# RWKV-7 decoder layer: the recurrence's inverse, folding and transposed tensors in batches of two units, projection steps in twos

### Which function is being tuned?

```python
def wkv_scan(r, w, k, v, a, b, s0):
    """S_t = S_{t-1} diag(w_t) + (S_{t-1} a_t) b_t^T + v_t k_t^T ; y_t = S_t r_t."""
    def step(s, inp):
        r_t, w_t, k_t, v_t, a_t, b_t = inp
        sa = jnp.einsum('nhvk,nhk->nhv', s, a_t)
        s = s * w_t[:, :, None, :] + sa[..., None] * b_t[:, :, None, :] + v_t[..., None] * k_t[:, :, None, :]
        return s, jnp.einsum('nhvk,nhk->nhv', s, r_t)
    s_T, ys = lax.scan(step, s0.astype(jnp.float32), xs)

# rwkv_branch: z = rmsnorm(x) @ w_in; r, k, v, xw, xa, xg = split of the token-shifted z
    logw = -jax.nn.softplus(-(decay_w0 + jnp.tanh(xw) @ decay_w2)) - 0.5
    decay = jnp.exp(-jnp.exp(logw))
    a = jax.nn.sigmoid(aaa_a0 + xa @ aaa_a2)
    kk = normalised heads of k * k_k;  k = k * (1 + (a - 1) * k_a)
    y, s_T = wkv_scan(r_h, w_h, k_h, v_h, -kk, kk * a_h, wkv0)
    out = (group_norm(y) + bonus) * g
```

### What does the change do?

The units are joined in 12 groups of two. The products of the inverse's levels (y, w, last_y, last_t), the transposed removals and values, the key-value products and the folding (zed, emm, enn) are each issued once for a group, 11 or 12 chunks wide, where they were issued once for a unit, 5 or 6 wide; VectorE's level operations are also twice as wide and half as many. SLOT is replaced by two lists, EVEN and ODD, that alternate. The 16 projection steps of a slot stand in twos, and in 11 of the 16 twos of an EVEN and an ODD slot a hop stands between the two steps. The chain of a group runs one stage later: the inverse of units 2d and 2d+1 is in slots 2d and 2d+1, their folding and hops are in slots 2d+2 and 2d+3 (3 hops in the even one, up to 9 in the odd one). The loop has two slots more at its end. The output product is now two separate sums, which VectorE adds. To make room, six preparation tensors lie where the first piece of the trunk's w_mix was prefetched, and that transfer is issued late in the recurrence.

```diff
+GC = 2 * UC
...
 FILLS = 16
-SLOT = ["weights", "decay", ("fill", 0), "grams", "squares",
-        ("fill", 1), "matrix", "zed",
-        ("fill", 2), "zed_out", ("y", 0), "rate",
-        ("fill", 3), "x0", "emm", "sums", ("y", 1),
-        ("fill", 4), "emm_out", "centre", "key_rate", "enn", ("w", 1), "enn_out",
-        ("fill", 5), ("y", 2), "hop",
-        ("fill", 6), "ksum", "keys", ("w", 2),
-        ("fill", 7), "var", "norms", ("y", 3), "hop",
-        ("fill", 8), "evac_k", "turned_keys", "decays", ("w", 3),
-        ("fill", 9), "keys_out", ("products", "k"), ("y", 4), "hop",
-        ("fill", 10), ("w", 4), "turned",
-        ("fill", 11), "key_rates", "cut_k", "removal", "turned_out", "bonus", "last_y", "hop",
-        ("fill", 12), ("products", "b"), "low_k", "spread", "akv",
-        ("fill", 13), "akv_out", "gate", "receptance", "last_t", "hop",
-        ("fill", 14), "hop",
-        ("fill", 15), "evac_r", "evac_v", "output", "cut_v"]
+EVEN = ["decay", ("fill", 0), ("fill", 1), "squares", "zed", "zed_out",
+        ("fill", 2), "centre", ("fill", 3), ("grams", 0), ("matrix", 0), "rate", "sums",
+        ("fill", 4), ("fill", 5), "emm", "ksum", "emm_out", "key_rate",
+        ("fill", 6), "var", ("fill", 7), ("grams", 1), "enn", ("matrix", 1), "enn_out", "keys", "norms",
+        ("fill", 8), "evac_k", ("fill", 9), ("y", 0), "turned", "x0", "turned_out", "decays", "keys_out",
+        ("fill", 10), "hop", ("fill", 11), ("y", 1), ("turned_keys", 0), ("keys_back", 0), "removal",
+        ("fill", 12), "hop", ("fill", 13), ("w", 1), ("turned_keys", 1), ("products", "k"), ("keys_back", 1), "key_rates", "bonus", "cut_k", "gate",
+        ("fill", 14), "hop", ("fill", 15), ("y", 2), ("products", "b"), "low_k", "receptance",
+        "evac_r", "evac_v", "cut_v"]
+ODD = ["decay", ("fill", 0), "hop", ("fill", 1), ("w", 2), "values", "squares", "values_out",
+       ("fill", 2), "hop", ("fill", 3), ("y", 3), "rate", "sums",
+       ("fill", 4), "hop", ("fill", 5), ("w", 3), "akv", ("output", 0), "key_rate", "akv_out",
+       ("fill", 6), "hop", ("fill", 7), ("y", 4), "ksum", "keys", "norms",
+       ("fill", 8), "evac_k", "hop", ("fill", 9), ("w", 4), "decays", "spread",
+       ("fill", 10), "hop", ("fill", 11), "last_y", "removal", ("products", "k"),
+       ("fill", 12), "hop", ("fill", 13), "last_t", "key_rates", "bonus", "cut_k", "low_k",
+       ("fill", 14), "hop", ("fill", 15), ("products", "b"), "receptance",
+       "hop", ("output", 1), "evac_r", "evac_v", "cut_v"]
 
 
...
+        sg, cs, pp, av, kn, km = (two(n, at) for n, at in zip(("sg", "cs", "pp", "av", "kn", "km"), weights_at[3:]))
...
-        GA, KB, AT, SV = matrix_at, [sb(f"KB{s}", UC, 2, C) for s in range(2)], [sb(f"AT{s}", UC, C) for s in range(2)], [sb(f"SV{s}", UC, 2, C) for s in range(2)]
...
+        GA, KB, AT, SV = matrix_at, sb("KB", GC, 2, C), sb("AT", GC, C), sb("SV", GC, 2, C)
...
+        Gs, X, XQ, across = sb("Gs", GC, Q), sb("X", GC, Q), sb("XQ", GC, Q), sb("across", GC, Q)
...
-        YQ, WQ = (bank(2)[:, i * UC * Q:(i + 1) * UC * Q].rearrange("p (c t) -> p c t", c=UC) for i in range(2))
-        FOLD, FOWN = bank(3)[:, 0:UW].rearrange("p (c t) -> p c t", c=UC), bank(3)[:, TAILP:TAILP + OT]
-        HOP = bank(4)[:, UW:UW + HD]
-        N = bank(4)[:, 0:UW].rearrange("p (c t) -> p c t", c=UC)
+        TK = G
+        YQ, WQ = (bank(i)[:, 0:GC * Q].rearrange("p (c t) -> p c t", c=GC) for i in (2, 4))
+        FOLD, FOWN = [bank(i)[:, 0:UW].rearrange("p (c t) -> p c t", c=UC) for i in (3, 4)], [bank(i)[:, TAILP:TAILP + OT] for i in (3, 4)]
+        HOP = bank(3)[:, 0:HD]
         ahead = {"k": bank(5), "v": bank(6), "r": bank(5)}
         ahead_of = lambda z, w: ahead[z]
...
+                    if name == "hop":
+                        u, c = 2 * (s // 2) - 2 + hop // UC, hop % UC
+                        if "hop" in steps and valid(u) and c < chunks_of(u):
+                            steps["hop"](u, c)
                         hop += 1
-                        continue
...
-                for dst, src, loaded in prefetch:
-                    sp.dma_start(dst, src).then_inc(loaded, 16)
...
+                        pool_p.wait(sp, ("b1", UNITS - 2))
+                        vec_p.wait(sp, ("a", UNITS - 2))
+                        act_p.wait(sp, ("pi", UNITS - 2))
+                        for dst, src, loaded in prefetch:
+                            sp.dma_start(dst, src).then_inc(loaded, 16)
...
+                def level_g(d, i):
+
+                    pe_i.wait(vec, (f"y{i}", d))
+                    vec_i.done((f"g{i}", d), nc.vector.tensor_tensor(gr(Gs, d), gr(YQ, d), over_group(level[:, i, :], d), ALU.mult))
...
+                def level_x(d, i):
+                    pe_i.wait(vec, (f"w{i}", d))
+                    vec_i.done((f"x{i}", d), nc.vector.tensor_tensor(gr(X, d), gr(WQ, d), gr(X, d), ALU.add))
+                    transposed(d, i)
...
+                def output(s, i):
+                    u = 2 * (s // 2) - 2 + i
+                    if valid_post(u):
+                        pe_c.wait(vec, ("y", u))
+                        vec_f.wait(vec, ("n", group(u)))
+                        after(vec, pe_o, "centre", u - QUNITS)
+                        vec_c.done(("yb", u), nc.vector.tensor_tensor(yb[:, :], FOWN[0], y1[:, :], ALU.add))
...
+                def each(d, out, stationary, moving):
+
+                    for c in range(group_chunks(d)):
                         for g, r in enumerate(blocks):
                             last = nc.tensor.matmul(out[r, c, :], stationary(r, c, g % 2), moving(r, c), start=True, stop=True)
                     return last
...
+                def level_y(d, i):
...
+                        vec_i.wait(pe, (f"x{i - 1}", d))
+                    pe_i.done((f"y{i}", d), each(d, YQ, lambda r, c, a: GA[r, r.start // HD, c, Q * a:Q * a + Q], lambda r, c: X[r, c, :] if i else ident4[r, :]))
...
+                def level_w(d, i):
+                    vec_i.wait(pe, (f"g{i}", d))
+                    vec_i.wait(pe, (f"xq{i - 1}", d))
+                    if i == 1 and d:
+                        vec_f.wait(pe, ("n", d - 1))
+                    pe_i.done((f"w{i}", d), each(d, WQ, lambda r, c, a: XQ[r, c, :], lambda r, c: Gs[r, c, :]))
...
+                def solve(d):
+                    act_i.wait(pe, ("last_t", d))
+                    vec_i.wait(pe, ("last_t", d))
+                    if d:
+                        vec_c.wait(pe, ("yb", 2 * d - 1) if tail(2 * d - 1) else ("s", chunks_of(2 * d - 1) - 1, 2 * d - 1))
+                    for u in members(d):
+                        for c in range(chunks_of(u)):
                             for h in range(2):
-                                last = nc.tensor.matmul(FOWN[half[h], own_at(c)], XI[s][half[h], c, :], RB[half[h], own_at(c)], start=True, stop=True)
-                    pe_f.done(("z", u), last)
-
-                def transitions(u):
-                    s = u % 2
-                    act_f.wait(pe, folded(u))
...
+                def additions(d):
+                    vec_f.wait(pe, ("m", d))
+                    act_i.wait(pe, ("akv", d))
+                    for u in members(d):
+                        for c in range(chunks_of(u)):
+                            for h in range(2):
+                                last = nc.tensor.matmul(FOLD[u % 2][half[h], c, :], at(KB, u)[:, c, h, :], at(SV, u)[:, c, h, :], start=True, stop=True)
+                        if tail(u):
+                            for c in own_chunks:
+                                for h in range(2):
+                                    last = nc.tensor.matmul(FOWN[u % 2][half[h], own_at(c)], at(SV, u)[:, c, h, :], HR[h][:, own_at(c)], start=True, stop=True)
+                    pe_f.done(("n", d), last)
...
-                    vec_f.wait(pe, ("n", u))
-                    vec_f.wait(pe, ("m1", u))
-                    if c:
-                        vec_c.wait(pe, ("s", c - 1, u))
+                    vec_f.wait(pe, ("n", group(u)))
+                    if c or u:
+                        vec_c.wait(pe, ("s", c - 1, u) if c else ("s", chunks_of(u - 1) - 1, u - 1))
+                    if valid_post(u - 1) and u % 2:
+                        vec_c.wait(pe, ("yb", u - 1))
                     if tail(u) and c == TAILC:
                         pe.wait_ge(s0_in[pair(u) % 2], 16 * (pair(u) // 2) + 16)
-                    pe_c.done(("s", c, u), nc.tensor.matmul(HOP, MT[:, c, :, :], state_at(u, c), start=True, stop=True))
...
+                def output(s, i):
+                    u = 2 * (s // 2) - 2 + i
                     if not valid_post(u):
                         return
...
                     for c in own_chunks:
                         for h in range(2):
-                            nc.tensor.matmul(FOWN[half[h], own_at(c)], SV[u % 2][:, c, h, :], HR[h][:, own_at(c)], start=True, stop=False)
-                        for h in range(2):
```

(62 more changed lines are left out.)

439 lines of the change are left out of this document (214 added, 225 removed).

### What does the profiler show before the change?

How to read it: one execution, slowest core, us unless ns; L and a number is a source line. 1 busy time by engine, 2 the same in 40 slices (tenths; PEclk the granted TensorE clock), 3 DMA queues, 4 the chain that set the end, 5 groups by cost and what they waited for, 6 DMA issues and landing times. The chain is left out here.

```text
span 1195.1 us, 44338 instructions; the slowest of 8 cores (1175.1 to 1195.1 us)
## 1 busy us (share of the span) xinstructions
PE 1091.1 (91%) x20178; PEld 925.0 (77%) x20178; DVE 484.0 (41%) x1176; ACT 482.4 (40%) x976; POOL 234.4 (20%) x210
## 2 busy tenths in 40 slices
PE   5499988879999999999899999899999998899997
PEld 3399975677777777777777777777777897899997
DVE  0701006335546546546445545546544432211003
ACT  4421115345445545545445445455444423131004
POOL 0611210022223232232222222222222200000000
PEclk9599999999999999999999999999998898899999
DMA  7051220040101001001001001000004302999930
GB/s 234 1 185 71 71 98 36 1 132 17 44 3 59 4 3 60 3 4 59 3 4 43 20 3 48 15 3 25 3 3 152 138 4 79 337 346 349 342 150 19
DMA packets 15538, 94.75 MB, mean 79 GB/s; under 512 B 3036, under 2 KB 6888, under 8 KB 8440
## 3 DMA queue, kind: packets, MB, share of 16 engines
q1 hardware_dynamic: 15352, 91.91, 22.6%
HBM read 90.00 MB, written 1.90 MB: 77 GB/s over the span
## 5 line engine op out<-in xcount | busy, mean ns | idle before, releaser
L106 PE MATMUL psum<-h_high,rwkv_w_high_k 128*128 128x384 f32 (+1 forms) x192 | 79.5, 414 | 7.8 <-DVE rwkv_w_low_k L968 5.5
L1047 DVE TENSOR_TENSOR rwkv_Gs<-psum,cst_sb 128x192 f32<-128x192 f32 (+1 forms) x120 | 41.5, 346 | 86.8 <-PE psum L1269 86.1
L106 PE MATMUL psum<-h_high,rwkv_w_high_v 128*128 128x384 f32 (+1 forms) x192 | 76.4, 398 | 0.0
L1269 PEld LDWEIGHTS psum<-rwkv_X,x 32*32 32x32 f32 x4352 | 47.0, 106 | 35.4 <-DVE rwkv_X L1061 28.1
L1269 PE MATMUL psum<-rwkv_X,x 32*32 32x32 f32 x4352 | 57.9, 195 | 17.3 <-DVE rwkv_X L1061 17.2
L751 POOL TENSOR_TENSOR rwkv_pp<-rwkv_cs,rwkv_sg 128x384 f32<-128x384 f32 x16 | 16.0, 1000 | 277.3 <-DVE rwkv_cs L997 277.3
L1269 PEld LDWEIGHTS psum<-rwkv_Gs,rwkv_XQ 32*32 32x32 f32 x4352 | 47.7, 107 | 26.1 <-issue 15.9
L1269 PE MATMUL psum<-rwkv_Gs,rwkv_XQ 32*32 32x32 f32 x4352 | 59.0, 196 | 6.8 <-DVE rwkv_Gs L1047 3.5
L106 PEld LDWEIGHTS psum<-h_high,rwkv_w_high_k 128*128 128x128 f32 x192 | 37.1, 193 | 35.1 <-issue 30.4
L107 PE MATMUL psum<-h_low,rwkv_w_high_k 128*128 128x384 f32 (+1 forms) x192 | 62.6, 326 | 1.2 <-issue 1.2
L108 PE MATMUL psum<-h_high,rwkv_w_low_k 128*128 128x384 f32 (+1 forms) x192 | 62.2, 324 | 1.0 <-issue 1.0
(11 more groups left out here) (310 smaller groups left out, 2622.8 us busy)
## 6 DMA issues: line engine op xcount, KB each, us to landing
end_ring<-in_w_ff SPq DMA_DIRECT2D x14, 2048.0 KB, 34.4
panel_raw<-in_panels SPq DMA_DIRECT2D x10, 1024.0 KB, 6.3
x<-in_w_kv SPq DMA_DIRECT2D x8, 1024.0 KB, 5.2
gate_tiles<-in_w_gates SPq DMA_DIRECT2D x4, 2048.0 KB, 19.3
x<-in_xT SPq DMA_DIRECT2D x4, 1028.0 KB, 15.2
x<-in_w_r SPq DMA_DIRECT2D x8, 512.0 KB, 5.9
end_ring<-in_w_out SPq DMA_DIRECT2D x2, 2048.0 KB, 23.5
x<-in_w_ff SPq DMA_DIRECT2D x2, 2048.0 KB, 36.5
```

What stands on the lines that cost most here:

```text
L106: nc.tensor.matmul(out, w_hi, x_hi, start=k == 0, stop=False)
L1047: vec_i.done((f"g{i}", n), nc.vector.tensor_tensor(nc_of(Gs, n), nc_of(YQ, n), over(level[:, i, :], n), ALU.mult))
L1269: last = nc.tensor.matmul(out[r, c, :], stationary(r, c, g % 2), moving(r, c), start=True, stop=True)
```

### How long did it take before?

| | before |
|---|---|
| median of 3 runs | 1199.92 us (1195.77 to 1202.66) |
| the profiled execution: its time, its span | 1197.02 us, 1195.1 us |
| spans of the 8 cores in it | 1175.1 to 1195.1 us |
| mean granted TensorE clock of the cores | 0.956 to 0.971 |
| TensorE matmul busy | 1091.1 us (91%) |
| VectorE busy | 484.0 us (41%) |
| ScalarE busy | 482.4 us (40%) |
| GpSimd busy | 234.4 us (20%) |
| stretch 350 to 750 us, inside the recurrence: TensorE, VectorE, ScalarE, GpSimd busy | 378.3, 218.1, 205.5, 104.0 us of 400 |

### What was expected?

TensorE was taken to bound the kernel, busy 378 of 400 us in mid-recurrence. Savings of 56 us less 12 us of costs made it 44 us faster: predicted 1156 us, range 1125 to 1185.

### What happened to the run time?

Run time went up by 3.9%.

| | before | after |
|---|---|---|
| median, measured side by side on one chip | 1201.1 us | 1261.2 us (1247.0 to 1304.9) |
| ratio, with its 95% interval | 1 | 1.0394 [1.0351, 1.0437] |
| mean granted TensorE clock of the cores, profiled execution | 0.956 to 0.971 | 0.900 to 0.924 |

The change made the kernel slower by about 47 us (0.0394 of 1201), where 44 us faster had been predicted. In some executions of every kernel one half of the chip runs at a lower clock than the other; the ratios leave those out, and where too few others were left no ratio is given.

What follows compares the result with a forecast made beforehand.

Steps and rivals of the forecast that it cites:

- Joined projection steps and vanished small steps save 47 us of TensorE's time: Recurrence: 192 joined twos of projection steps save 23 us; 204 vanished inverse, transpose and folding steps save 24 us.
- Half of the waits for X go, 9 us: Inverse levels: two projection steps between levels halve TensorE's waits for the level before's X, 9 us over the recurrence.
- The drain, the hops at the end with no projection left between them, costs 10 us more: Last folding to centring, 15.2 us before: folding of two units and 11 hops without gate products, 10 us more.
- 2 us of new waits at the start: Start of the recurrence: new TensorE waits cost 2 us, counted with the drain against the saving.
- In the worst case 0.5 us at 20 places a group: Bunched wider VectorE and ScalarE steps delay levels or hops: 120 us, 1276 us; half gives about 1216; slower 0.09.

### Why was the prediction wrong, point by point?

The main cause: **the new fixed order of the steps leaves TensorE standing at some 40 new places of the recurrence, 1.3 us each in the mean, and behind many of these stops its granted clock falls from 2.4 to 1.2 GHz.** Per core idle time in the recurrence (the part of the kernel that the change touches) rose by 48.5 us (40.0 to 88.5), and what its half-clock stretches took above their full-clock price by 52.0 us (13.5 to 65.5); together 100.5 us, against 58.1 us that the joined batches save. (The new waits are 57 us a core, and stops without any wait grew by 15; 16 us of waits for X and some smaller ones went.) Four runs show it. With all the batches kept and three things of the order moved (the product for the bonus one projection pair later; evac_k, the step that takes the k projection out, ahead of the norms; the low parts of the weights worked by GpSimd instead of VectorE) the kernel took 1192.0 us, 0.982 [0.973, 0.990] of before. With the level batches cut in two again and the order left, it took 1277.9 us, 1.052 of before, and the clock stayed low (0.905 to 0.928 on six cores; the other two also had 0.81 for 163 us in the trunk, so 1.052 is somewhat too high, and by the recurrence alone it is 818 us against 804). With 24 stops of 2.3 us put into the kernel before, batches narrow as ever, its recurrence took 75.5 us more on the four cores whose records there show only the two levels, 33.5 of them idle time and 42.0 half clock. And with 27 made stops of 0.9 us and 21 of 1.9 us a core in the kernel before, a fall of the clock followed on 2 of 102 short ones and 61 of 84 long ones (four cores; stops that began in full clock).

**"Joined projection steps and vanished small steps save 47 us of TensorE's time": right, somewhat too small.** The price of the recurrence at full clock (each pair of successive TensorE records at its mean distance there) fell by 58.1 us, 698.8 to 640.7. Two rows of the kernel after show the projection part:

```profile
303.25 0.44 PE L107 MATMUL psum<-h_high,rwkv_w_high_v 128*128 128x384 f32 x1
...
304.50 1.02 PE L1335 MATMUL psum<-rwkv_X,x 32*32 32x32 f32 x96
305.45 0.66 PE L1311 MATMUL psum<-cst_sb,rwkv_BK 64*128 64x64 f32 x12
```

Two projection steps take 1.25 us from start to start where two single ones took 2 x 0.72: 0.19 us saved, 0.18 predicted. A pair with a hop between took 1.46 us with the hop (420.29 to 421.75). A double level batch of 96 takes 0.95 us to the next start; in the kernel before one of 48 took 0.55 (301.57 to 302.12), two of them 1.10: 0.15 us saved for the one change of shape that vanishes, 0.12 predicted. Cutting the nine level batches of a group in two, with a projection between, gave 28.5 us of price back.

**"Half of the waits for X go, 9 us" (X is the inverse as far as the levels have built it): right in direction, too small.** They went from 17.4 to 1.3 us per core.

**"The drain, the hops at the end with no projection left between them, costs 10 us more": right.** From the last folding to the centring it was 15.2 us before. In the kernel after:

```profile
1024.73 2.57 PE L1381 MATMUL psum<-rwkv_KB,rwkv_XI 64*64 64x64 f32 x44 [0.47 <-DVE rwkv_ST L1150]
...
1052.31 0.78 PE L1272 MATMUL psum<-rwkv_yb,rwkv_centre 128*128 128x132 f32 x2 [0.49 <-DVE rwkv_yb L1158]
```

27.6 us, so 12.4 more. Part of that is clock too: its last hops stand 1.13 us apart.

**"2 us of new waits at the start": the step that failed.** The waits of the old order were counted, and the ones of the new order were not looked for; they were given 2 us, only at the start. They came all through the recurrence, the mean of the cores in us: hops (the product that carries the state to the next chunk) for their state ST 13.4; hops behind the low parts of the weights 10.5; the bonus product for its input sg_tail 11.0; the r projection behind the mix zk 9.4; the next pair's k projection behind the mix zr 7.6 (0.7 before); three steps of the drain 5.3. Those whose rows were read have one form: one of VectorE's in-order steps waits for another engine or is long, and what TensorE needs next stands behind it in the same queue. The clearest is a hop that waited 3.02 us for a step that itself takes 0.28 us (VectorE's rows):

```profile
640.43 2.09 DVE L1005 TENSOR_TENSOR rwkv_w_low_k<-x,rwkv_w_high_k 128x512 fp32r<-128x512 f32 x2 [1.05 <-ACT rwkv_w_high_k L831]
642.55 0.28 DVE L1150 SCALAR_TENSOR_TENSOR rwkv_ST<-psum,rwkv_PC,rwkv_NS 128x64 f32<-128x64 f32 x1
```

TensorE's hop starts at 642.94 with "issue" as its releaser: the profile names no wait, and only the other queue's row shows what it was.

Before the change a projection stood between any two dependent steps. Joining the projections in twos doubles the cover at half of the places and takes it away at the others. The X chain got the cover; bonus, r projection and some hops lost it.

**"In the worst case 0.5 us at 20 places a group": the right danger, the wrong shape.** It was 3 to 4 places for each group of two units and 0.7 to 2.4 us each in the mean. Short stops of 0.5 us would have been the cheap kind; the next point says why the long ones are not.

**That the clock would stay was assumed without a word; this term, put at nothing, missed by 52 us.** The mean granted clock of the cores went from 0.956-0.971 to 0.900-0.924. The stops of TensorE in full clock and how many of them a fall of the clock followed within 4 us (the reach of my count), all eight cores:

| length of the stop, us | before: stops, followed | after: stops, followed |
|---|---|---|
| 0.5 to 1.0 | 257, 36 | 81, 10 |
| 1.0 to 1.5 | 20, 9 | 84, 41 |
| 1.5 to 2.0 | 10, 8 | 91, 71 |
| over 2.0 | 16, 16 | 63, 60 |

The kernel before had mostly short stops, and few of them were followed by a fall. The change traded many short ones for about as many long ones: of 1 us or more there are 46 before and 238 after. In the records a fall then lasts some 8 us (177.6 us in 22.9 stretches) and costs about 3 us of time (65.5/22.9). This is correlation in these two kernels; the two runs with made stops in the kernel before show the cause. The Trainium skill, page "TensorE: Matmul & The Clock Gate", section "A second HAM failure mode: psum-queue depth-cycling", describes a kernel whose TensorE "micro-idles between MM groups" and whose clock therefore goes back and forth between its two levels. The runs here agree: behind 24 made stops a core came 19.9 of 24.1 falls.

**What the joined batches cost by themselves.** Stops without any wait, in the middle of a batch, rose from 10.1 us (10.9 a core) to 25.2 us (22.6 a core); cutting the level batches brought them back to 18.1. They are a real price of long batches of small products, but the minor one: some 4 of the 23 falls a core came behind them, and they stayed (31 us) in the kernel whose order was mended. An example, with the row that precedes it:

```profile
421.75 0.90 PE L1335 MATMUL psum<-rwkv_Gs,rwkv_XQ 32*32 32x32 f32 x83
423.06 0.25 PE L1335 MATMUL psum<-rwkv_Gs,rwkv_XQ 32*32 32x32 f32 x5 [0.41 <-issue]
```

What stays open: how the 39 us that remain (803.3 to 738.4, less the 20.2 of the bonus step and the 6.0 of the low parts) divide between evac_k's place and the three moves acting together. (738.4 us is the recurrence with all three moved; moving the bonus step alone took 20.2 us off the 803.3, the low parts alone 6.0.) evac_k was not moved alone. Nor was the change of the output product into two sums, or the late prefetch, tried by itself; the trunk behind the recurrence took no longer (186.6 and 185.1 us).

### What carries over to other kernels?

When a change reorders an in-order pipeline, don't only take the old waits off: walk the new list engine by engine, and for every dependent step of the bounding engine add up what stands ahead of its producer in that producer's queue, with the other engines' waits in it. Count stops by length, not only their sum: here 24 stops of 2.3 us cost 75 us, because the granted clock fell behind them, while it fell behind 2 of 102 made stops of 0.9 us. And read TensorE's busy time beside its clock: 1091.1 and 1092.1 us looked like no change and stood for 58 us less work price and 52 us of half clock.

### What did the runs show of the hardware that I had not expected?

- TensorE at 88% busy still loses its full clock to single stops: of 154 stops of 1.5 us or more after the change 131 were followed by a fall to 1.2 GHz. At this level the distance of the projection's matmuls is 0.32 us instead of 0.18, and that of the narrower ones 0.22 instead of 0.12.
- Stops without a wait come at fixed places of the program: the records at which they fall are whole multiples of 256 TensorE records apart, or one off (matmuls, weight loads and semaphore waits counted together), and a packet of 16 KB on the instruction queue lands 1 to 2 us ahead of the restart (159 packets, 2.61 MB in the run). They last 0.3 to 4.4 us. That TensorE waits for its own instructions there is my reading of these two rows, and no run tested it; it fits that they grew where small products follow each other some 10 ns apart (96 records in 0.95 us). In the two longest of core 0 (4.4 and 3.7 us, up to 931.81 and 939.38) data transfers kept the DMA engines busy all the time, and in the next two (3.7 and 3.2 us) for 0.55 and 0.46 of it; the one of 3.7 us at 437.7 to 441.36:

```profile
437.47 0.23 PE L1435 MATMUL psum<-rwkv_RT,rwkv_s 64*64 64x4 f32 x3
441.36 0.16 PE L1435 MATMUL psum<-rwkv_RT,rwkv_s 64*64 64x4 f32 x1 [3.66 <-issue]
```

  The Trainium skill, page "Advanced Engine Details and Errata", section "ISA Cache", gives a line of 16 KB that holds 256 instructions; the spacing of the stops agrees with it.
